# Scores over 64 rows side by side without padded copies, first transfers in halves and in sequence

### What does this kernel compute?

```python
h = rmsnorm(x, norm_mix_g); proj = h @ w_in
q, k, v, lru_u, lru_g = split(proj)            # 512 columns each
# 4 heads, two softmax maps of 64 columns per head, values of 128 columns
s = einsum('bhiqd,bhikd->bhiqk', qblk, kt)     # both maps i, contraction over d = 64
p = softmax(where(dist >= 0, s - slopes * dist, -inf))
p = p[:, :, 0] - lam * p[:, :, 1]
attn_out = rmsnorm(p @ v, subln_g) * (1 - lambda_init)
lru_out = rg_lru(conv4(lru_u)) * gelu(lru_g)
x = x + concat(attn_out, lru_out) @ w_out
x = x + square(relu(rmsnorm(x) @ w_up)) @ w_down
return rmsnorm(x, final_g)
```

### What does the change do?

A unit's scores are contracted over 64 rows for each map, straight from the projected queries in AM, with no QP. TensorE issues map 0 of unit n alternately with map 1 of unit n - 1; at the last unit of a head and pair of query blocks the two maps come one after the other. Each unit's S buffer is released to ScalarE once its map 1 is written. Waits on the new semaphore s_half stand between a unit's two maps. The first input chunk and the weights are loaded in halves, one after the other (the chunk, the K weights and the second chunk, then the others); projections wait for halves. TensorE runs 240 matmuls of ones ahead of its work. The first slices of the second stage's weights wait for fewer groups of the last chunk. The planner's assumed durations are changed alike, so the static order of all engines changes.

```diff
-NS, NPT, NQP, NF, NR = 3, 6, 3, 3, 3
+NS, NPT, NF, NR = 3, 6, 3, 3
 SCRATCH = 4096
+NWARM = 240
...
+def closes_pair(n):
+
+    return n + 1 == NU or UNITS[n + 1][0] != UNITS[n][0]
+
+
+def scored_by(n):
+
+    return n if closes_pair(n) else n + 1
...
+def set_before(S):
+
+    if S >= 2:
+        return set_groups(S - 2)
+    return [g for g in groups_of(7) if g[0] in ("kv", "qu")[S]]
...
+            def map_scores(n, m):
+
+                p, h, u = UNITS[n]
+                rows = slice(64 * m, 64 * m + 64)
+                for x, kb in enumerate(key_blocks(n)):
+                    c0 = (2 * x + m) * 128 if u == 0 else m * 256 + x * 128
+                    q0 = p * 256 + (128 if u == 0 else x * 128)
+                    yield e.matmul(S[n % NS][:, c0:c0 + 128],
+                                   lhsT=K[rows, kb // 4, h, kb % 4 * 128:(kb % 4 + 1) * 128],
+                                   rhs=AM[rows, h, q0:q0 + 128], start=(m == 0 and x == 0),
+                                   stop=(m == 1 and x == 1 and not is_diag(n)))
+
+            def scored(n, ins):
+                if is_diag(n):
+                    ins = e.matmul(S[n % NS][:], lhsT=ident, rhs=negm.unsqueeze(1).to_broadcast([128, 4, 128]),
+                                   start=False, stop=True)
+                ins.then_inc(s_s, 1)
+
             def scores(n):
+
+
                 p, h, u = UNITS[n]
-                i = 4 * p + h
-                B = S[n % NS]
-                Qp = QP[i % NQP]
-                w.wait_ge(s_qp, count["qp", i])
+                w.wait_ge(s_qev, count["qev", p, h // 2])
                 if n >= NS:
                     w.wait_ge(s_ex, n - NS + 1)
-                for x, kb in enumerate(key_blocks(n)):
+                for kb in key_blocks(n):
                     w.wait_ge(s_kev, count["kev", kb // 4, h])
-                    kT = K[:, kb // 4, h, kb % 4 * 128:(kb % 4 + 1) * 128]
-                    for m in range(2):
-                        if u == 0:
-                            q0, c0 = m * 256 + 128, (2 * x + m) * 128
-                        else:
-                            q0 = c0 = m * 256 + x * 128
-                        ins = e.matmul(B[:, c0:c0 + 128], lhsT=kT, rhs=Qp[:, q0:q0 + 128],
-                                       start=(x == 0 and m == 0), stop=(x == 1 and m == 1 and not is_diag(n)))
-                if is_diag(n):
-                    ins = e.matmul(B[:], lhsT=ident, rhs=negm.unsqueeze(1).to_broadcast([128, 4, 128]), start=False,
-                                   stop=True)
-                ins.then_inc(s_s, 1)
+                if n and not closes_pair(n - 1):
+                    w.wait_ge(s_half, n)
+                    for one, ins in zip(map_scores(n, 0), map_scores(n - 1, 1)):
+                        pass
+                    one.then_inc(s_half, 1)
+                    scored(n - 1, ins)
+                else:
+                    for one in map_scores(n, 0):
+                        pass
+                    one.then_inc(s_half, 1)
+                if closes_pair(n):
+                    w.wait_ge(s_half, n + 1)
+                    for ins in map_scores(n, 1):
+                        pass
+                    scored(n, ins)
...
+            w.wait_ge(s_ones, 1)
+            for i in range(NWARM):
+                e.matmul(S[NS - 1][:, 0:128], lhsT=ones_bf[:], rhs=ones_bf[:], start=True, stop=True)
...
-            def pair_queries(i):
-                p, h = ph(i)
-                w.wait_ge(s_qev, count["qev", p, h // 2])
-                w.wait_ge(s_cpool, 2)
-                if i >= NQP:
-                    w.wait_ge(s_s, last[i - NQP] + 1)
-                q = AM[:, h, p * 256:(p + 1) * 256]
-                e.tensor_copy(out=QP[i % NQP][0:64, 0:256], in_=q[0:64, :])
-                e.tensor_copy(out=QP[i % NQP][64:128, 256:512], in_=q[64:128, :]).then_inc(s_qp, 1)
...
         def pool_program(e):
             w = Lane(e)
-            e.dma_start(out=wgate_b[:], in_=wgate[:, :, :]).then_inc(d_gate, 16)
-            e.memset(ones_bf[:], 1.0)
-            e.memset(ones_f[:], 1.0)
-            e.memset(onec[:], 1.0)
-            e.memset(qc[:], 0.25)
-            e.memset(mhalf[:], -0.5).then_inc(s_cpool, 1)
-
-            def chunk(c):
+            e.memset(ones_bf[:], 1.0).then_inc(s_ones, 1)
+
+            def chunk(c, q):
                 if c >= 2:
                     w.wait_ge(s_f, f_upto(groups_of(c - 2)))
                     w.wait_ge(s_sq, count["sq", c - 2, 1])
-                e.dma_start(out=X[c % 2][:], in_=xb[c]).then_inc(d_x[c % 2], 16)
+                elif c:
+                    w.wait_ge(d_wst[WK][0], 16)
+                e.dma_start(out=X[c % 2][:, 4 * q:4 * q + 4, :],
+                            in_=xb[c][:, 4 * q:4 * q + 4, :]).then_inc(d_x[c % 2][q], 16)
 
             def places():
 
-                for i in range(NQP):
-                    ins = e.memset(QP[i][:], 0.0)
-                ins.then_inc(s_cpool, 1)
+                e.memset(ones_f[:], 1.0)
+                e.memset(onec[:], 1.0)
+                e.memset(qc[:], 0.25)
+                e.memset(mhalf[:], -0.5).then_inc(s_cpool, 1)
+                e.dma_start(out=wgate_b[:], in_=wgate[:, :, :]).then_inc(d_gate, 16)
                 w.wait_ge(d_const, 64)
                 e.memset(V[:, 1:16, :, 128:129], 1.0)
...
-                w.wait_ge(s_f, f_upto(set_groups(Sx - 2) if Sx >= 2 else groups_of(7)))
+                w.wait_ge(s_f, f_upto(set_before(Sx)))
...
                 if kind == "wst":
-                    g = a[0]
-                    if g == WG:
+                    g, q = a
+                    if g == WK:
+                        chunk_half(w, 0, 0)
+                    elif g == WG:
                         casts_done(w, WK)
-                    e.dma_start(out=stages[g], in_=win[g]).then_inc(d_wst[g], 16)
+                    else:
+                        chunk_half(w, 1, 0)
+                    e.dma_start(out=stages[g][:, 4 * q:4 * q + 4, :],
+                                in_=win[g][:, 4 * q:4 * q + 4, :]).then_inc(d_wst[g][q], 16)
...
```

More of the change, by code:

```diff
@@ L198, in casts, with sources, both @@
         return [("wc", g, c8) for g in gs for c8 in range(8)]
+    def sources(c, g, q):
+        return [("xd", c, q)] + [("wc", g, c8) for c8 in range(4 * q, 4 * q + 4)]
+    def both(c, g):
+        return sources(c, g, 0) + sources(c, g, 1)
     for g in range(5):
-        P.add("SP", ("wst", g), 0.1, g, casts(WK) if g == WG else [])
-        P.add("DQ", ("wsd", g), 10.0, (1, 2, 3, 5, 6)[g], [("wst", g)])
+        for q in range(2):
+            P.add("SP", ("wst", g, q), 0.1, g, (casts(WK) if g == WG else [("xd", 0, 0)] if g == WK else
+                  [("xd", 1, 0)]) + ([("wst", g - 1, 1)] if g and not q else [("wst", g, 0)] if q else []))
+            P.add("DQ", ("wsd", g, q), 3.6, (1, 3, 4, 5, 6)[g], [("wst", g, q)])
         for c8 in range(8):
             e = cast_engine(g, c8)
-            P.add(e, ("wc", g, c8), {"DVE": 0.45, "ACT": 0.62, "POOL": 0.72}[e], -1, [("wsd", g)])
+            P.add(e, ("wc", g, c8), {"DVE": 0.45, "ACT": 0.62, "POOL": 0.72}[e], -1, [("wsd", g, c8 // 4)])
     for c in range(NC):
         gs = groups_of(c)
-        P.add("POOL", ("x", c), 1.2, 0.2, [fin(g) for g in groups_of(c - 2)] if c >= 2 else [])
-        P.add("DQ", ("xd", c), 10.0, 4 * c, [("x", c)])
         for hh in range(2):
+            P.add("POOL", ("x", c, hh), 0.7, 0.2 if c else -2,
+                  [fin(g) for g in groups_of(c - 2)] if c >= 2 else [("wsd", WK, 0)] if c else [])
+            P.add("DQ", ("xd", c, hh), 3.6 if c or hh else 6.0, 2 * c if c < 2 else 4 * c, [("x", c, hh)])
             prev = ([("F", ("st", c), "a")] if hh else ([("F", ("st", c - 1), "b")] if c else []))
-            P.add("ACT", ("sq", c, hh), 1.8, 1.4, [("xd", c)] + prev)
+            P.add("ACT", ("sq", c, hh), 1.84, 1.4 if c else -1, [("xd", c, hh)] + prev)
         group(("st", c), 1.0, 2, [("sq", c, 0)], [("sq", c, 1)])
@@ L226, in make_plan @@
         for h in range(4):
-            group(("k", c, h), 1.78, base, [("xd", c)] + casts(WK) + (bc if c or h > 1 else []))
+            group(("k", c, h), 1.78, base, sources(c, WK, 0) + (bc if c or h > 1 else []), sources(c, WK, 1))
             P.add("DVE", ("kev", c, h), 0.69, 0, [fin(("k", c, h)), ("rb", c)] + (casts(WK, WG) if c >= 4 else []),
@@ L230, in make_plan @@
         for s in range(4):
-            group(("v", c, s), 1.78, base + 1, [("xd", c)] + casts(WV) + bc)
+            group(("v", c, s), 1.78, base + 1, sources(c, WV, 0) + bc, sources(c, WV, 1))
             P.add("ACT" if v_on_act(c) else "DVE", ("vev", c, s), 0.69, 0,
@@ L234, in make_plan @@
         for i in range(2):
-            group(("q", c, i), 1.9, base + 2, [("xd", c)] + casts(WQ) + bc)
+            group(("q", c, i), 1.9, base + 2, both(c, WQ) + bc)
             P.add("DVE", ("qev", c, i), 0.69, 0, [fin(("q", c, i)), ("rb", c)], give=("q", c, i))
@@ L239, in make_plan @@
```

(70 more changed lines are left out.)

### Where does the old version spend its time?

How to read it: one execution, slowest core, us unless ns; L and a number is a source line. 1 busy time by engine, 2 the same in 40 slices (tenths; PEclk the granted TensorE clock), 3 DMA queues, 4 the chain that set the end, 5 groups by cost and what they waited for, 6 DMA issues and landing times.

```text
span 1169.2 us, 24280 instructions; the slowest of 8 cores (1162.6 to 1169.4 us)
## 1 busy us (share of the span) xinstructions
PE 1058.7 (91%) x8515; PEld 636.7 (54%) x8640; DVE 613.2 (52%) x1231; ACT 619.7 (53%) x924; POOL 234.4 (20%) x254
## 2 busy tenths in 40 slices
PE   0779798889999999999699999999999899999994
PEld 0355556666768768777577544444444344444441
DVE  1278869787756754657522434343447243433435
ACT  1355958879898998988989321211222221211221
POOL 2122525434123240232421200000003200000000
PEclk9799899989999999999899999999999899999997
DMA  9702020202020020000850755444446634444403
GB/s 235 215 1 38 2 37 1 38 2 38 2 38 3 2 38 2 2 2 2 133 157 2 190 84 84 76 73 73 73 73 141 148 57 83 77 73 73 72 2 143
DMA packets 9621, 75.51 MB, mean 65 GB/s; under 512 B 1184, under 2 KB 1568, under 8 KB 1696
## 3 DMA queue, kind: packets, MB, share of 16 engines
q0 software_dynamic: 6480, 46.40, 24.6%
q1 hardware_dynamic: 3024, 27.56, 6.7%
HBM read 111.97 MB, written 8.39 MB: 103 GB/s over the span
## 4 chain that ended last, share of the span: by engine, by line
PE 79%; issue 7%; DVE 6%; ACT 5%; DMA 2%; POOL 1%; DVEq 0%; ACTq 0%; SPq 0%; another core or an unknown queue 0%; POOLq 0%
PE F L603 51%; PE O L727 11%; PE S L706 9%; PE F L651 4%; DMA X<-xb 2%; PE F L596 1%; ACT PT L814 1%; PE F L630 1%; DVE UC L984 1%; DVE RI L1007 1%; PE F L657 1%; DVE OC L1036 1%; ACT L799 1%; PE F L626 0%; ACT SQ L761 0%
## 5 line engine op out<-in xcount | busy, mean ns | idle before, releaser
L814 ACT ACTIVATE PT<-S,BT 128x512 bf16<-128x512 f32 x512 | 321.4, 699 | 40.6 <-PE S L706 36.9
L727 PE MATMUL O<-V,PT 128*128 128x129 bf16 x2176 | 213.4, 222 | 27.2 <-ACT PT L814 14.2
L706 PE MATMUL S<-QP,K 128*128 128x128 bf16 x2176 | 212.0, 221 | 4.5 <-DVE QP L1022 1.9
L727 PEld LDWEIGHTS O<-V,PT 128*128 128x128 bf16 x2176 | 149.5, 98 | 73.8 <-issue 48.3
L850 ACT ACTIVATE AM<-R 128x512 bf16<-128x512 f32 x64 | 40.1, 629 | 238.1 <-DVE R L1088 204.5
L1088 DVE SCALAR_TENSOR_TENSOR R<-F,RBM 128x512 f32<-128x512 f32 x128 | 88.4, 691 | 136.2 <-PE F L603 135.9
L603 PE MATMUL F<-X,WIN 128*128 128x512 bf16 x476 | 125.8, 394 | 35.4 <-DMA X<-xb 27.8
L706 PEld LDWEIGHTS S<-QP,K 128*128 128x128 bf16 x2176 | 147.2, 99 | 18.9 <-issue 9.0
L603 PE MATMUL F<-AM,WS 128*128 128x512 bf16 x622 | 150.7, 379 | 1.9 <-DVE X L1096 0.3
L603 PE MATMUL F<-LM,WS 128*128 128x512 bf16 x620 | 151.3, 379 | 1.1
L603 PE MATMUL F<-V,WS 128*128 128x512 bf16 x503 | 111.8, 382 | 0.6 <-issue 0.2
(11 more groups left out here) (113 smaller groups left out, 1169.4 us busy)
## 6 DMA issues: line engine op xcount, KB each, us to landing
WS<-wml POOLq DMA_DIRECT2D x36, 1024.0 KB, 13.9
X<-xb POOLq DMA_DIRECT2D x8, 1024.0 KB, 8.8
K<-win SPq DMA_DIRECT2D x2, 2048.0 KB, 23.1
X<-xo SPq DMA_DIRECT2D x2, 2048.0 KB, 12.4
K<-xo SPq DMA_DIRECT2D x2, 2048.0 KB, 12.2
yT<-X SPq DMA_DIRECT2D x4, 1024.0 KB, 9.0
yT<-K SPq DMA_DIRECT2D x4, 1024.0 KB, 4.0
V<-win SPq DMA_DIRECT2D x1, 2048.0 KB, 24.2
```

Source lines behind the costliest of these rows:

```text
L706: ins = e.matmul(B[:, c0:c0 + 128], lhsT=kT, rhs=Qp[:, q0:q0 + 128], start=(x == 0 and m == 0), stop=(x == 1 and m == 1 and not is_diag(n)))
L727: ins = e.matmul(O[:, m, o0:o0 + 129], lhsT=Pt[:, p0:p0 + 128], rhs=V[:, kb, h, :], start=(u == 0 and x == 0), stop=(x == 1 and is_diag(n)))
L814: ins = e.activation(out=Pt[:], in_=B[:], func=AF.Exp, bias=BT[:, col:col + 1], scale=0.125)
```

### How long did it take before?

| | before |
|---|---|
| median of 3 executions | 1170.57 us (1170.48 to 1174.27) |
| profiled execution, time | 1171.39 us |
| profiled execution, span of the slowest core | 1169.2 us |
| spans of the cores | 1162.6 to 1169.4 us |
| granted TensorE clock, mean of a core | 0.970 to 0.976 |
| TensorE (PE) busy | 1058.7 us, 91% |
| ScalarE (ACT) busy | 619.7 us, 53% |
| VectorE (DVE) busy | 613.2 us, 52% |
| exponentials PT, 512 instructions | 321.4 us, 699 ns each |
| score matmuls, 2176 | 212.0 us, 221 ns each, overlapped |
| value matmuls, 2176 | 213.4 us, 222 ns each, overlapped |

### What was predicted before the run?

TensorE was taken to lead the attention stage, ScalarE close behind, with the scores' time on the path. From 1170.6 us, minus 45 (scores), minus 9 (start), plus 14 (given back) gave 1130.6 us; predicted 1130, between 1106 and 1156 us.

### Did it help?

New time over old: 1.0115, so slower.

The changed kernel takes 1184.65 us (median of 4 executions, 1183.71 to 1187.4) against 1170.81 us before in the same comparison: a ratio of 1.0115, 95% interval 1.009 to 1.0141. It is slower by 1.15%, a small change but clear of the noise. The forecast was 1130 us and faster.

What follows compares the result with a forecast made beforehand.

Steps and rivals of the forecast that it cites:

- If two halves run at once, 0.11 us goes for each of 544 units, 60 us.: Attention scores on TensorE: two maps' half-row matmuls running at once would save 0.11 us per unit, 60 us in all.
- I count three quarters: minus 45 us.: Attention scores: three quarters of the 60 us counted, as simultaneous matmuls and fitting weight loads were unproven; minus 45 us.
- the scores' term: Attention scores on TensorE: the saving forecast from overlapping the two maps' matmuls, minus 45 us.
- Projections can start near 20 us. Minus 9 us.: Kernel start: first projections near 20 us instead of 29.35 us, the other transfers still needed; minus 9 us.
- Given back: a freed TensorE meets ScalarE. Plus 14 us.: Attention stage: ScalarE has only 12.5 us to spare in 146 us and scores are released later; plus 14 us.
- A unit's scores are released only with the next unit's first half.: Attention stage: one of three score buffers no longer serves as lead; counted within the plus 14 us.
- the way to slower: Attention: no overlap, each exponential waits 0.05 us more, 27 us, against the start's 9 us; about 1188 us.

### Why was the prediction wrong?

The main cause of the outcome: TensorE pays about 95 ns whenever it goes from matmuls over 128 rows to matmuls over 64 rows, and again on the way back. The change puts each unit's scores over 64 rows between value, projection or MLP matmuls over 128 rows, so it crosses this boundary twice for each of 535 groups of scores. By the median distances in the trace, 535 x (93 + 96) ns is 101 us of TensorE, and the overlap saves about 52 us. With the boundary taken away, by contracting over all 128 rows in the same order with the same waits, the kernel took 1146.0 us in place of 1184.7, 38.6 us less.

The distances between all starts of the slowest core from 17.3 us on, added up for these two kernels, close this account (a distance counts up to the recorded end of its matmul, the rest of it as time without work):

| changed kernel less the one with all 128 rows | us |
|---|---|
| inside the groups of scores (42.7 against 95.0) | -52 |
| into and out of the groups (177.3 against 84.9) | +92 |
| all other matmuls (883.7 against 875.4) | +8 |
| TensorE without work (49.5 against 58.0) | -9 |
| sum | +40 |

The boundaries less the overlap are 40 us, on the engine that sets the time; the two profiled spans differ by 40.5 us. The 8 us of the other matmuls go with the clock: in the changed kernel it is at 1.2 GHz for 27 us from 498 us on, with all 128 rows for 7 us, and half of the 20 us between them is 10 us of work, as an estimate. The time without work takes as much back.

- **"If two halves run at once, 0.11 us goes for each of 544 units, 60 us."** Right in mechanism, and near in size. The second matmul of a pair starts 4 ns after the first, and with both maps put on the same 64 rows, so that nothing could overlap, the kernel took 1242.8 us, 58.2 us more than the changed one. Against scores over 128 rows it is 98 ns a unit, about 52 us. The Trainium skill, "TensorE: Matmul & The Clock Gate", section "Why this matters for your kernels", states that matmuls in distinct row groups run at once and start at most 4 ns apart; the trace agrees with its 4 ns.
- **"I count three quarters: minus 45 us."** This step failed. A quarter was held back for weight loads that might not fit under one stream, and that was near enough: the next pair follows after 62 ns, not 56. But the cost of going from one form to the other was put at nothing, without a reason. It lies outside the group: 149 ns from the last score matmul to the next one over 128 rows and 153 ns from the last value matmul to the first score matmul, where both were 56 to 57 ns. So the scores' term was not minus 45 but about plus 40 us. (Against the kernel with the new start and the old scores the change of the scores costs 25.4 us; what comes with it gives 13.2 us back, see below.) The first weight load past a boundary starts only with its own group, where loads ran ahead before. The Trainium skill, "TensorEngine Tiling (Array Packing)", section "Key Properties", states that changing the tiling mode, not just the tile, drains TensorE; the trace is in line with it, with 93 and 96 ns more at each change, though 149 ns is still less than the 216 to 227 ns recorded for one score matmul. The profile before could not show the price, since it had no matmul over 64 rows; but how often the two kinds would alternate could be counted from it.
- **"Projections can start near 20 us. Minus 9 us."** Right in direction, and near in size partly by luck. With the old scores and only the new start, warming matmuls and earlier weight slices, the kernel took 1159.2 us against 1171.7, minus 12.4 us. Projections started at 25 us, not 20, and the first scores at 61 us, hardly before the 62 us of old; TensorE had done about 11 us more of matmuls by 88 us.
- **"Given back: a freed TensorE meets ScalarE. Plus 14 us."** It didn't come to this. TensorE was not freed: from 292 to 438 us it was busy for 143.1 of 146 us as before, and ScalarE's busy time there fell from 133.5 to 118.8 us, in part because the new order puts fewer attention units there (124.3 us with all 128 rows in that order). ScalarE waited 65.4 us for scores between 292 and 640 us, where it had waited 27.5, and in the faster kernel with all 128 rows still 55.3 us: these waits were not what the time was lost by.
- **"A unit's scores are released only with the next unit's first half."** This was counted as a loss, and as the way to slower (1188 us, without overlap). The time came near that figure by chance, for another reason: the halves do overlap. With the late release kept and all 128 rows the kernel took 1146.0 us, 13.2 us less than the kernel with the new start and the old scores. So the late release together with the missing query copies and the other order costs nothing in sum. Which of the three brings the 13.2 us was not tried.

An order of work made for the measured cost of the scores won nothing back: 1187.2 us.

### What carries over to other kernels?

Count the changes between row configurations, not only the matmuls. For matmuls of 128 columns, two side by side over 64 rows save 52 ns (56 less 4), each further pair saves 46 ns (112 less 62 and 4), and a crossing there and back costs 189 ns. By these distances four pairs in a run only break even, and five pay; this kernel has two. That is an estimate, as no run here made the groups longer. When a group's busy time falls and the whole gets slower, read the distance from the last start of one group to the first start of the next, also for the groups that were not changed. A one-line variant that keeps order and waits and changes only the rows separates such a cost from everything else that a rewrite moves, but compare the granted clock of the two as well. And compare counts of matmuls in a window only between kernels with the same order.

### What did the runs show of the hardware?

- Two score matmuls over rows 0 to 63 and 64 to 127, into different banks, start 4 ns apart, and the next pair 62 to 63 ns later; their weight loads fit in between.
- On the same 64 rows the distance is 56 ns, as over 128 rows (66 ns after the first matmul past a boundary): fewer rows alone bring nothing.
- The boundary costs 93 ns towards 128 rows and 96 ns towards 64 rows at the 2.4 GHz level, whichever matmul stands on the other side: score to projection is 148 ns, and a projection of 512 columns to a score 312 ns, where 216 ns is its own distance.
- Busy time doesn't show the boundary: the score matmuls went from 212.0 to 160.9 us busy, and the value matmuls only from 213.4 to 218.9 us.
- During a wait of TensorE of 4.9 to 7.1 us in the attention stage the granted clock fell to 0.50 in five of these kernels; it stayed there for 27 to 38 us over the cores of the changed kernel, 41 to 51 us with both maps on the same 64 rows, 17 us with the order made for longer scores, 7 us with all 128 rows and 7 to 10 us before.
